# Expert loop of a decoder layer: row transposes cut to the item's width, bodies laid widest first, one test for unused items, two weight units loaded at once

## What was changed

A body transposes and copies only the 128-row chunks that its own width has. An item's first product starts when seven of the eight transposed slices are there, and waits for the last before its last step. Class 0 is tested first and leaves by one branch; the other classes are tested after it in the old order, and the last needs no test. The bodies lie in memory from the widest to the narrowest, and the branch past them is given a hint placed ahead of the loop. SyncE issues the first two weight units without waiting for the first gather.

```diff
 def width_tests(nc, eng, cls):
-    ahead = [nc.cur_bb]
-    for w in range(1, len(WIDTHS) + 1):
-        on = f"width_is_not_{w}" if w < len(WIDTHS) else "width_end"
-        eng.br_eq(cls, w, on_true=f"width_{w}", on_false=on)
-        if w < len(WIDTHS):
-            ahead.append(nc.switch_bb(on, parent=ahead[-1]))
-    nc.switch_bb("width_end", parent=ahead[0])
+    ahead = []
+    here = nc.cur_bb
+    eng.br_eq(cls, 0, on_true="width_end", on_false="width_is_not_0")
+    ahead.append(nc.switch_bb("width_is_not_0", parent=here))
+    for w in range(1, len(WIDTHS)):
+        eng.br_eq(cls, w, on_true=f"width_{w}", on_false=f"width_is_not_{w}")
+        ahead.append(nc.switch_bb(f"width_is_not_{w}", parent=ahead[-1]))
+    eng.br(f"width_{len(WIDTHS)}")
+    nc.switch_bb("width_end", parent=here)
     return ahead
 
-def width_bodies(nc, eng, ahead):
-    eng.br("widths_passed")
+def width_bodies(nc, eng, ahead, exit_ahead):
+    eng.br("widths_passed").branch_hint(exit_ahead)
     eng.addr_align(256)
     here = nc.cur_bb
-    for w, n in enumerate(WIDTHS):
-        with nc.body(f"width_{w + 1}", parent=ahead[w], valid_engines=[eng.engine]):
-            yield n
+    for w in range(len(WIDTHS), 0, -1):
+        with nc.body(f"width_{w}", parent=ahead[w - 1], valid_engines=[eng.engine]):
+            yield WIDTHS[w - 1]
             eng.br("width_end")
             eng.addr_align(256)
...
-            sp.wait_ge(rows_gathered, 16 * CH)
             first = sp.value_load(m.items[0:1, 0:1], min_val=0, max_val=E - 1)
             for u in range(RAW):
+                if u == 2:
+                    sp.wait_ge(rows_gathered, 16 * CH)
                 load_unit(u, first)
...
-            def rows_out(base, k):
+            def rows_out(base, k, n=CT):
                 act.wait_ge(rowsT_psum, base + (k + 1))
-                s.activation(rowsT[:, k, :], m.bank(2 + k % 2)[:, 0:CT], ACT.Copy).then_inc(rowsT_ready, 1)
+                s.activation(rowsT[:, k, 0:n], m.bank(2 + k % 2)[:, 0:n], ACT.Copy).then_inc(rowsT_ready, 1)
...
-                        rows_out(i * KD + KD, k)
+                        rows_out(i * KD + KD, k, n)
...
-            def transpose_rows(k):
-                for c in range(CH):
-                    r = min(P, CT - c * P)
+            def transpose_rows(k, n=CT):
+                for c in range(-(-n // P)):
+                    r = min(P, n - c * P)
...
             pe.reg_load(class_reg, m.items[0:1, TAB:TAB + 1])
+            exit_ahead = pe.mark_branch_hint_location()
             pe.addr_align(256, offset=8, max_nops=0)
             with pe.Fori(0, MAX_ITEMS) as i:
                 ahead = width_tests(nc, pe, pe.snap(class_reg))
-            for n in width_bodies(nc, pe, ahead):
-                pe.wait_ge(rowsT_ready, i * KD + KD)
+            for n in width_bodies(nc, pe, ahead, exit_ahead):
+                pe.wait_ge(rowsT_ready, i * KD + (KD - 1))
...
-                        product(m.bank(2 + 2 * (u % 2) + c), u, c, rowsT, range(KD),
-                                n).then_inc(done, 1)
+                        bank = m.bank(2 + 2 * (u % 2) + c)
+                        if u == 0 and c == 0:
+                            product(bank, u, c, rowsT, range(KD - 1), n)
+                            pe.wait_ge(rowsT_ready, i * KD + KD)
+                            product(bank, u, c, rowsT, (KD - 1,), n).then_inc(done, 1)
+                        else:
+                            product(bank, u, c, rowsT, range(KD), n).then_inc(done, 1)
...
                 for k in range(2):
-                    transpose_rows(k)
+                    transpose_rows(k, n)
...
-                    transpose_rows(d)
+                    transpose_rows(d, n)
```

## The computation

```python
logits = xt @ w_router + b_router             # 1024 rows, 32 experts
top_val, top_idx = lax.top_k(logits, 4)
gate = softmax(top_val)                       # each row goes to 4 experts
...
gu = xb @ w_gate_up[e] + b_gate_up[e]         # 1024 -> 2 x 1024
g, u = jnp.split(gu, 2, axis=-1)
g = jnp.minimum(g, 7.0)
u = jnp.clip(u, -7.0, 7.0)
act = (u + 1.0) * (g * jax.nn.sigmoid(1.702 * g))
y = act @ w_down[e] + b_down[e]               # 1024 -> 1024
...
y = segment_sum(y_rows * row_w[:, None], row_tok, num_segments=1024)
```

## Where the time went without the edit

| what | value |
|---|---|
| median of 3 runs | 2776.37 us (2775.9 to 2783.65) |
| profiled execution, own time | 2776.15 us |
| its span in the trace | 2774.2 us |
| TensorE (PE) busy | 2559.0 us, 92% of the span |
| VectorE (DVE) / ScalarE (ACT) / GpSimd (POOL) busy | 868.6 / 574.0 / 352.1 us |
| expert loop on TensorE | 654.6 to 2578.3 us |
| mean granted TensorE clock | 0.963 |
| queue q1, the weights above all | 464.48 MB, 51.8% of 16 engines over the span |

### Its profile

The page is one execution under the profiler, slowest core; times in us unless marked ns, Lnnn a source line. Parts: engine busy times, 40 slices in busy tenths (PEclk is TensorE's granted clock), DMA queues, the critical chain, the costliest instruction groups (busy, mean ns, idle before and its releaser), DMA issues. The chain is left out here.

```text
span 2774.2 us, 43805 instructions
## 1 busy us (share of the span) xinstructions
PE 2559.0 (92%) x16230; PEld 2114.1 (76%) x16231; DVE 868.6 (31%) x2112; ACT 574.0 (21%) x1064; POOL 352.1 (13%) x398
## 2 busy tenths in 40 slices
PE   8978998985999989898898999999999999999697
PEld 4534675553766989898897999999999999999343
DVE  3335664443211222222222232222222222222264
ACT  4323554211011001111111111111111111111344
POOL 2010300112010011111111111211112111121011
PEclk9989999986999999999999999999999999999899
DMA  4001002004343556566777788888888878888531
GB/s 175 0 8 37 30 1 83 26 31 149 115 154 122 180 192 205 191 223 206 231 239 235 231 273 257 263 276 256 277 264 266 284 250 286 264 271 279 195 138 44
DMA packets 451249, 500.03 MB, mean 180 GB/s; under 512 B 31656, under 2 KB 433080, under 8 KB 450096
## 3 DMA queue, kind: packets, MB, share of 16 engines
q1 hardware_dynamic: 419680, 464.48, 51.8%
q0 software_dynamic: 31472, 34.15, 3.9%
HBM read 507.76 MB, written 59.08 MB: 204 GB/s over the span
## 5 line engine op out<-in xcount | busy, mean ns | idle before, releaser
L1469 PE MATMUL ps<-rowsT,raw 128*128 128x128 f32 (+6 forms) x8192 | 1100.5, 298 | 81.5 <-issue 68.3
L1469 PEld LDWEIGHTS ps<-rowsT,raw 128*128 128x128 f32 x8192 | 1051.5, 193 | 131.2 <-issue 92.0
L1469 PE MATMUL ps<-act_f,raw 128*128 128x128 f32 (+6 forms) x4096 | 593.8, 299 | 0.0
L1469 PEld LDWEIGHTS ps<-act_f,raw 128*128 128x128 f32 x4096 | 527.9, 191 | 31.3
L1415 DVE TENSOR_SCALAR yT<-ps,bias_now 128x128 f32<-128x128 f32 (+2 forms) x256 | 100.0, 391 | 555.7 <-PE ps L1469 555.0
L1363 POOL DMA_INDIRECT y_choices<-y_out,idx_now x96 | 95.9, 999 | 1376.3 <-ACT y_out L1384 1320.1
L1375 ACT ACTIVATE rowsT<-ps 128x320 f32<-128x320 f32 x264 | 115.4, 437 | 731.8 <-PE ps L1479 727.5
L1400 ACT ACTIVATE sig<-gate 128x256 f32<-128x256 f32 (+2 forms) x128 | 61.7, 482 | 923.6 <-DVE gate L1438 923.6
L1444 DVE TENSOR_SCALAR up<-ps,bias_now 128x128 f32<-128x128 f32 (+2 forms) x256 | 100.2, 391 | 437.2 <-PE ps L1469 437.2
L1438 DVE TENSOR_SCALAR gate<-ps,bias_now 128x128 f32<-128x128 f32 (+2 forms) x256 | 100.1, 391 | 376.3 <-PE ps L1469 372.8
L1479 PE MATMUL ps<-ident,rows 128*128 128x128 f32 (+1 forms) x792 | 156.6, 279 | 13.9 <-DMA rows<-h_rows,idx_next 13.9
(11 more groups left out here) (271 smaller groups left out, 1669.5 us busy)
## 6 DMA issues: line engine op xcount, KB each, us to landing
raw<-in_w_gate_up SPq DMA_DIRECT2D x262, 1024.0 KB, 5.3
raw<-in_w_down SPq DMA_DIRECT2D x128, 1024.0 KB, 5.5
choices<-y_choices SPq DMA_DIRECT2D x8, 2048.0 KB, 8.2
xa<-in_x SPq DMA_DIRECT2D x16, 512.0 KB, 10.4
ring<-in_w_in SPq DMA_DIRECT2D x4, 1440.0 KB, 16.1
ring<-in_w_out SPq DMA_DIRECT2D x2, 2048.0 KB, 10.9
h_rows<-ring SPq DMA_DIRECT2D x8, 512.0 KB, 2.6
late_weights<-in_w_ple_gate SPq DMA_DIRECT2D x8, 512.0 KB, 5.9
```

Of the source, the lines that this page charges most:

```text
L1469: last = nc.tensor.matmul(bank[:, 0:n], raw[u % RAW][:, k, c * P:(c + 1) * P], x[:, k, 0:n], start=(k == 0), stop=(k == KD - 1))
```

## Forecast, written ahead of the run

The prediction took TensorE to bound the expert loop. Its terms, 53 + 14 + 13 + 11 + 3 + 6 = 100 us off 2776, gave 2676 us, with a range of 2625 to 2710 us.

## Measured

New time over old: 0.9684, so faster.

The changed kernel took 2691.44 us (median, 2686.11 to 2698.62) against 2779.98 us of the kernel before, measured beside it: ratio 0.9684, 95% interval 0.9653 to 0.9714. That is about 88 us off. The profiled execution took 2686.11 us, with a span of 2684.1 us.

What follows compares the result with a forecast made beforehand.

Steps and rivals of the forecast that it cites:

- the main term: Expert loop, 128-wide items: with one chunk of transposes kept, 53 us saved over 18 items.
- The main cause: Expert loop: TensorE bounds it, busy almost without a gap, and no load of weights shows as a wait.
- The rival that the prediction priced: 128-wide body, farthest from the tests, fetched anew every item: 117 us, ending at 2799 us; slower by over 0.3%: chance 0.04.
- The prediction's argument against the rival: Expert loop: repeated runs of far bodies idle only 0.74 us, which speaks against fetching the 128-wide body anew each item.
- The 128-wide items: Expert loop: one chunk's transposes kept saves 0.37 us a slice, 3.0 us an item, 53 us over 18 items.
- The wait between items: Ahead of narrow items: split first product and shorter copy hide nearly all 13.2 us of waits on ScalarE's last copy, 13 us.
- The wide items: 12 other used items: ten lose only the 64-row transpose, 0.17 us a slice, some 14 us together.
- The start: Ahead of the loop's first product: early units may save part of the 7.98 us idle, counted as 3 us.
- The layout inside the loop: Idles ahead of items: new layout may remove some and give the 128-wide body one; 6 us saved.
- The prediction's guess that these idles are code being fetched: Idles ahead of first products: they look like code being fetched; no size of its own.
- The end: Behind the last item: of 21.8 us TensorE idle, GpSimd's scatter holds the barrier for about half; 11 us saved.

## Review

### Why the prediction was right, and where its terms were off

The prediction gave 2676 us with a range of 2625 to 2710 us: 100 us off. 88 us came off, so the direction, the main term and the range held; several of the smaller terms did not.

**The main cause holds: TensorE bounds the expert loop, and it has fewer transposes to do.** TensorE's busy time fell by 88.5 us and the time by 88 us. With only the narrow transposes and copies put into the kernel before, the ratio was 0.9713 and the expert loop 78.2 us shorter; with everything else of the change and full transposes, the ratio was 0.9931 and the loop 19.2 us shorter. The whole change has 0.9684 and 90.7 us. The two parts add up to 97.4 us, more than the whole, because the long idles ahead of items come out differently in each kernel (60.3 us in the first, 43.9 us in the second, 50.8 us in the changed one). The rival that the prediction priced, the 128-wide body fetched anew in every item for 117 us, did not appear: that body, now farthest from the tests, had one 5.45 us idle at its second run and 1.07 us from then on. A once-only form of it did appear: the one idle and the slow products behind it took 6.1 us. The prediction's argument against the rival rested on a 0.74 us idle, which is the 136-wide body's third run; its 6.48 us, called a first run, is the second. The first had idled too:

```profile
1467.68 31.64 PE L1469 MATMUL ps<-rowsT,raw 128*128 128x136 f32 x256 [6.46 <-issue]
```

**The 128-wide items: predicted 3.0 us each, measured 3.15 us, 3.28 us with the narrow transposes alone.** The prediction took 0.37 us a slice from the time of the three transposes. A slice in truth gives 0.50 us: 0.41 us at the transposes and 0.09 us at the product behind them, which a block of 64 rows had made longer. Over eight slices that is 4.0 us, of which 0.85 us is given back, most of it at the item's end. So the prediction was near by two misses that offset each other, the slice too small and the end not counted. These rows of the changed kernel's timeline show the end (idle time and its releaser in brackets):

```profile
1796.56 0.28 ACT L1380 ACTIVATE rowsT<-ps 128x128 f32<-128x128 f32 x1 [1.73 <-PE ps L1484]
...
1796.75 0.14 PEld L1496 LDWEIGHTS ps<-ident,yT 128*128 128x128 f32 x1 [0.35 <-DVE yT L1420]
...
1798.14 4.06 PE L1474 MATMUL ps<-rowsT,raw 128*128 128x128 f32 x34 [1.07 <-issue]
```

The row transposes used to cover VectorE's last eviction; now TensorE's last output transpose waits 0.35 us for it, and the idle behind it is 1.07 us instead of 0.77 us.

**The wait between items: predicted 13 us saved, measured nothing saved.** The profile of before put 13.2 us down to ScalarE's last copy, 0.77 us an item, and the prediction believed the name. In the kernel before, the last copy ended at 2528.80 us, 0.66 us ahead of the product at 2529.46 us:

```profile
2528.36 0.44 ACT L1375 ACTIVATE rowsT<-ps 128x320 f32<-128x320 f32 x1 [2.08 <-PE ps L1479]
```

With the whole change but full transposes, the product no longer waited for that copy; the one it did wait for had ended 3.34 us earlier, and the idle was 0.94 us, still put down to ScalarE. In the changed kernel the last copy ends at 1796.84 us, 1.30 us ahead of the product, and the idle is 1.07 us; with the first product whole again it was 1.07 to 1.13 us, so the split is worth about 0.04 us an item. With the old tests, the old order of the bodies and no hint it was 0.90 to 0.95 us, so these three together cost about 0.15 us an item; the new test for class 0 is the likely one, but it was not tried alone. That TensorE's own branches fill the idle is inferred from this; no run took them out.

**The wide items: the size was off both ways.** The prediction took 12 of the 32 used items for wider than 128 and counted ten that lose a 64-row transpose; 32 less 18 is 14, and twelve of them lose it (three of 200, two of 176, one of 160, two of 144, four of 136) beside two of 320. It gave them 14 us. With the narrow transposes alone, the stretch of the 14 wide items shrank by 19.2 us (1015.9 to 996.7 us). Losing the 64-row block was worth more than the 0.17 us a slice that was estimated: the row transposes of a slice fell from 0.52 to 0.18 us in a 200-wide item. But at 136 to 176 rows the second block is itself only 8 to 48 rows high and costs as the 64-row one did, so in a 136-wide item they fell only from 0.52 to 0.36 us. With each kept chunk transposed as a full 128 x 128 block, the loop shortened by a further 33.9 us, of which about 10 us are a long idle that went missing.

**The start: predicted 3 us, measured 6.4 us, and by another part of the change.** From the first transpose to the first product 15.36 us became 8.96 us. With the early units kept and the old order of bodies, tests and no hint restored, the 7.97 us idle ahead of the first product was back. The early units give nothing here; the new order, tests and hint together do. The instruction queue (q8 of the profile) agrees: two of its packets fall into that idle of 7.98 us before and of 7.97 us with the old order, and none into the 1.59 us of the changed kernel.

**The layout inside the loop: predicted 6 us saved, measured hardly any, and a loss by the closest comparison.** The idles of 5 us or more ahead of later items sum to 50.8 us, against 52.4 us before (60.4 us less the first). With everything of the change but the order, the tests and the hint they sum to 45.7 us, and the stretch from the first to the last 128-wide item took 8.5 us less than in the changed kernel. The idles moved. Before, most widths idled at their first run (7.76 us ahead of the first 176-wide item, 1.04 us ahead of the second). After, the next width often follows without a stop, and its second run idles instead: 1.55 and 6.05 us for the two 176-wide items, 0.85 and 5.45 us for the first two 128-wide ones. The 144-wide body, though next in memory, idled 5.89 and 5.75 us. The 200-wide items got worse, 10.57 and 11.43 us where it was 7.66 and 8.21 us, with one instruction packet more each; why is open, as the same layout with full transposes has 7.58 and 7.96 us.

The prediction's guess that these idles are code being fetched is borne out by the instruction queue. These are the idles of 5 us or more ahead of an item, with the packets of q8 that fall into each:

| kernel | idle, us (packets) |
|---|---|
| before | 7.98 (2), 7.66 (1), 8.21 (2), 7.76 (1), 8.12 (1), 7.75 (2), 6.46 (1), 6.48 (2) |
| changed | 10.57 (2), 11.43 (3), 6.05 (1), 5.89 (1), 5.75 (2), 5.68 (2), 5.45 (1) |

None falls into any of the shorter idles ahead of an item, 0.52 to 1.89 us in these two kernels, and the five variants show the same division. The Trainium skill, page "Runtime: NRT & Kernel Launch", section on instruction fetch mechanics, says that code is prefetched in sequence only and that a taken branch to a place outside the fetched window must wait for a fetch. The trace agrees for most first runs: the 176-, 160-, 136- and 128-wide bodies, each next in memory, start after 0.85 to 1.55 us. The 144-wide one does not fit. From 1703.46 us to the end of the loop, 17 runs of the 128-wide body and the branches between them, no instruction packet lands at all. The instruction queue's records are about 16 KB each in this profile (1.10 MB in 67 packets), the block size which that page gives.

**The end: predicted 11 us, measured 6.2 us.** The idle behind the last item is 15.65 us, against 21.81 us. With the old tests, the old order and no hint it is 21.69 us, so these three together save 6 us; they were not tried apart. Two instruction packets fall into that idle before and none after. The prediction took GpSimd's scatter to hold the barrier for half of the idle. GpSimd's last scatter instruction ends at 2499.3 us and the next stage begins 10.5 us later, at 2509.8 us; before, 16.7 us lay between them. What fills the 10.5 us is open.

**Sum.** Predicted: 53 + 14 + 13 + 11 + 3 + 6 = 100 us. Measured in the loop, 90.7 us: 47.4 us between the first and the last 128-wide item, 27.2 us in the wide items, 9.6 us in the last item and behind it, 6.4 us at the start. The 47.4 us are 17 items x 3.15 us, less 6.1 us for the one idle that is new there: 4.38 us of idle time above the usual, and 1.74 us of slower products behind it.

### What to carry to other kernels

On an engine that bounds a stage, work cut by a bound that the code already knows (here the sorted width) comes off for the larger part (3.15 of 4.0 us an item here); look next at what that work had covered at the end of the item, for a second engine's latency comes out there. A releaser's name on a wait of under 1 us is a guess: compare its end with the start of the work that waited, before counting on removing it. The instruction queue's packets tell an idle in which code is fetched from one that is not. Leave small transposes at full height where the rows behind are harmless: 128 rows cost less than 8 to 64 here.

### What the runs showed of the hardware

**A transpose of 64 rows or fewer costs more than one of 128.** Blocks of 8, 16, 32, 48, 64 and 72 rows occur here. Among float32 transposes between 128-row work at full clock, a full block took 0.11 us from start to start. In a 136-wide item 128 and 8 rows took 0.36 us and delayed the products behind them by 0.10 us; made two full blocks, they took 0.22 us. A second block of 48 rows made the pair 0.39 us long, the third one of 64 rows made the three 0.52 us long, where three full ones take 0.33 us. A second block of 72 rows took 0.07 us (0.18 us for the pair, less the 0.11 us of a full block). The Trainium skill, page "TensorEngine Tiling (Array Packing)", section Key Properties, says that changing the tiling mode, not just the tile, drains TensorE. The runs agree with it: the extra 0.14 us and the 0.10 us after it go away when all blocks have 128 rows. The records do not show a mode, so that it is this drain stays an inference. In the whole kernel the ratio went from 0.9684 to 0.9565, about 24 us of it by this and 10 us by a long idle that went missing.

**The long idles ahead of an item are the ones with instruction packets in them.** In the seven traces 50 idles of TensorE ahead of an item last 5 us or more, 5.3 to 11.8 us, and each has one to three packets of the instruction queue in it; the short ones, 0.5 to 2.4 us, have none. Which engine a packet was for, the view does not say. This is the queue's row for 1697 to 1704 us of the changed kernel, around the one idle among its 128-wide items (packets, MB, share of 16 engines):

```profile
q8 instruction: 1, 0.02, 1.3%
```

**A long idle costs more than itself.** In the changed kernel the second 128-wide item idles 5.45 us, and its first product runs slow. By windows (us, busy us with instructions of PE, PEld, DVE, ACT and POOL, granted clock, DMA share, GB/s):

```profile
1697.00:1704.00 7.00, 1.43 (x9) 1.00 (x8) 0.53 (x2) 2.16 (x3) 3.00 (x3) 0.74 0.79 256
1704.00:1708.00 4.00, 4.00 (x25) 4.00 (x24) 0.35 (x1) 0.00 (x0) 0.53 (x2) 0.61 0.00 0
1708.00:1712.00 4.00, 4.00 (x39) 4.00 (x38) 0.70 (x2) 0.42 (x1) 1.78 (x3) 1.00 0.40 82
```

Most of the window behind the idle ran at the lower of the clock's two levels, 1.2 GHz instead of 2.4 GHz (granted 0.61 on average), and gave 25 matmul records (two to a product) where the next 4 us gave 39. The row of the products shows 30.59 us instead of 28.85 us, so the idle's real price is 4.38 + 1.74 us.
